# First group of input projections computed ahead of the norm's rstd, scaled on its way out of the bank

**Profiler page.** How to read it: one execution, slowest core, us unless ns; L and a number is a source line. 1 busy time by engine, 2 the same in 40 slices (tenths; PEclk the granted TensorE clock), 3 DMA queues, 4 the chain that set the end, 5 groups by cost and what they waited for, 6 DMA issues and landing times.

```text
span 753.2 us, 9727 instructions
## 1 busy us (share of the span) xinstructions
PE 668.7 (89%) x4004; PEld 361.9 (48%) x4004; DVE 246.9 (33%) x466; ACT 119.1 (16%) x206; POOL 40.5 (5%) x69
## 2 busy tenths in 40 slices
PE   0999997558689799999999999999999999999994
PEld 0888886436344544434434444354344343443531
DVE  7984679966963601101101111011011110110113
ACT  2123420005501401001001010010010100100102
POOL 2250004320000000000000000000000000000000
PEclk9999999668889899999999999999999999999998
DMA  8944306005102649699999999999999999999921
GB/s 330 384 150 178 110 5 236 18 13 213 57 1 65 224 194 423 272 379 417 422 420 422 421 421 422 421 422 422 422 421 422 421 423 422 422 422 422 421 110 57
DMA packets 32298, 223.02 MB, mean 296 GB/s; under 512 B 3600, under 2 KB 3728, under 8 KB 6288
## 3 DMA queue, kind: packets, MB, share of 16 engines
q1 hardware_dynamic: 32272, 222.65, 72.5%
HBM read 221.59 MB, written 1.05 MB: 296 GB/s over the span
## 4 chain that ended last, share of the span: by engine, by line
PE 79%; DVE 16%; ACT 2%; issue 1%; DMA 1%; SPq 0%; ACTq 0%; DVEq 0%
PE banks L958 30%; PE banks L993 15%; PE banks L600 9%; PE banks L930 8%; PE banks L937 8%; PE banks L812 3%; DVE spread L1466 2%; DVE spread L1752 1%; PE banks L978 1%; DMA xs<-in_xT 1%; DVE spread L1478 1%; DVE spread L1479 1%; DVE spread L1472 1%; DVE spread L1473 1%; PE banks L716 1%
## 5 line engine op out<-in xcount | busy, mean ns | idle before, releaser
L958 PE MATMUL banks<-ring,spread 128*64 128x512 f32 x992 | 219.2, 594 | 1.2 <-ACT spread L1231 1.2
L958 PEld LDWEIGHTS banks<-ring,spread 128*64 128x64 f32 x992 | 75.9, 137 | 139.1 <-issue 137.8
L993 PE MATMUL banks<-ring,spread 128*64 128x512 f32 x512 | 113.4, 595 | 11.5 <-DVE spread L1752 11.5
L1730 DVE TENSOR_TENSOR spread<-kept_hq,work 128x256 f32<-128x256 f32 x33 | 13.9, 421 | 218.4 <-PE banks L958 212.7
L600 PE MATMUL banks<-xs,ring 128*128 128x256 f32 x352 | 80.6, 388 | 5.5 <-DVE xs L1330 5.5
L993 PEld LDWEIGHTS banks<-ring,spread 128*64 128x64 f32 x512 | 41.0, 137 | 73.6 <-issue 58.7
L600 PEld LDWEIGHTS banks<-xs,ring 128*128 128x128 f32 x352 | 67.5, 194 | 17.9 <-issue 8.8
L1750 DVE TENSOR_TENSOR spread<-banks,spread 128x512 f32<-128x512 f32 x16 | 16.9, 1058 | 150.2 <-PE banks L958 150.2
L937 PE MATMUL banks<-spread 128*128 128x512 f32 x128 | 59.2, 606 | 1.2 <-ACT spread L1243 1.2
L930 PE MATMUL banks<-spread,sml 128*128 128x128 f32 x256 | 52.2, 286 | 2.2 <-DVE flag_i L1737 2.2
L1231 ACT COPY spread<-banks 128x512 f32<-128x512 f32 x32 | 17.2, 589 | 212.2 <-PE banks L930 212.2
(11 more groups left out here) (370 smaller groups left out, 529.4 us busy)
## 6 DMA issues: line engine op xcount, KB each, us to landing
ring<-in_w_up SPq DMA_DIRECT2D x64, 1024.0 KB, 11.0
ring<-in_w_down SPq DMA_DIRECT2D x64, 1024.0 KB, 8.7
ring<-in_w_gate SPq DMA_DIRECT2D x60, 1024.0 KB, 11.4
ring<-in_w_in SPq DMA_DIRECT2D x11, 1024.0 KB, 18.9
spread<-in_w_out SPq DMA_DIRECT2D x1, 4096.0 KB, 13.9
early<-in_w_gate SPq DMA_DIRECT2D x2, 1024.0 KB, 6.3
xs<-in_xT SPq DMA_DIRECT2D x2, 512.0 KB, 5.8
xs<-in_x SPq DMA_DIRECT2D x1, 1024.0 KB, 5.0
```

The lines of the kernel that those rows point to most:

```text
L958: m_ = mm(bank[64 * ab:64 * ab + 64, :], xg[:, c, 64 * ab:64 * ab + 64], (extra_w(u, ab) if extra else unit_w(u, ab))[:, cc * 512:(cc + 1) ...
L993: m_ = mm((d0, d1)[n][64 * ab:64 * ab + 64, :], hT[:, c, 64 * ab:64 * ab + 64], unit_w(u, ab)[:, cc * 1024 + n * 512:cc * 1024 + (n + 1) * ...
```

**Old kernel.**

| | us |
|---|---|
| median of three runs (lowest to highest) | 755.58 (754.53 to 757.5) |
| the profiled execution: its time / its span | 754.86 / 753.2 |
| busy in the span: TensorE matmuls, VectorE, ScalarE, GpSimd | 668.7, 246.9, 119.1, 40.5 |
| rstd ready for VectorE | 15.2 |
| VectorE begins and ends the eight slices | 19.11 to 23.24 |
| TensorE's projections 0, 1 and 2 | 19.74 to 42.51 |
| the sine of S5's angles done (ScalarE) | 19.7 |
| TensorE's head sums begin (line 636) | 44.6 |

**Reference program.**

```python
def rms_norm(x, w, eps=RMS_EPS):
    xf = x.astype(jnp.float32)
    y = xf * lax.rsqrt(jnp.mean(xf * xf, axis=-1, keepdims=True) + eps)
    return (y * w.astype(jnp.float32)).astype(x.dtype)
...
    for l in range(DEPTH):                    # DEPTH = 1, SEQ = 256, D_MODEL = 1024
        hn = rms_norm(h, norm1_w[l])
        proj = hn @ w_in[l]                   # 11 groups of 256 columns
        hq, hf, hi, hg, su, rw, lg, lx = jnp.split(proj, _splits(COL_SIZES), axis=-1)
...     # four mixers (HGRN2, S5, RWKV-7, RG-LRU), output projection, residual
...     # then 32 SwiGLU experts behind a two-level router, and a final norm
```

**Change tried.** VectorE first writes the input times the norm's weight, without rstd, to a free part of the ring of weights (`x_plain`), and group 0 multiplies from there. The matmul that sums the squares stands behind the first block of group 0, and ScalarE takes over the squares of the second half of the input. Group 0 is taken from its bank by VectorE with a multiplication by rstd, where ScalarE copied it. The reduction of S5's angles now stands behind the eight scaled slices and behind that multiplication, and the mixing of "wag" ahead of the first half of the tables.

```diff
--- before.py
+++ after.py
@@ -328,6 +328,7 @@
 
         wo = spread[:, :].rearrange("p (c n) -> p c n", c=DC)
         xT_t = xs[:, :].rearrange("p (c t) -> p c t", c=DC)
+        x_plain = ring[:, 22528:24576].rearrange("p (c t) -> p c t", c=DC)
         hN = xs[:, :].rearrange("p (b d) -> p b d", b=TB)
         cosT = spread[:, 0:2048].rearrange("p (j t) -> p j t", j=S5_T)
         sinT = spread[:, 2048:4096].rearrange("p (j t) -> p j t", j=S5_T)
@@ -584,9 +585,6 @@
             mm = pe.matmul
             pe.wait_ge(consts, 1)
 
-            pe.wait_ge(sq_dve, 1)
-            i = mm(ps[2][:, 0:SEQ], ones[:, :], w(0)[:, 0:SEQ], start=True, stop=True)
-            i.then_inc(ms_mm, 1)
             AR = w(0, 2).rearrange("p (m r t) -> p m r t", m=NM, r=2)
 
             def project(g, b):
@@ -595,10 +593,10 @@
                     if g >= 2:
                         pe.wait_ge(proj_kept, g - 1)
                 for c in range(DC):
-                    if g == 0 and b == 0:
-                        pe.wait_ge(xn_ready, c + 1)
+                    if g <= 1 and b == 0:
+                        pe.wait_ge(xn_ready, DC * g + c + 1)
                     i = mm(ps[g % 2][:, b * SEQ:(b + 1) * SEQ], win(g)[:, c, b * P:(b + 1) * P],
-                           xT_t[:, c, :], start=c == 0, stop=c == DC - 1)
+                           (x_plain if g == 0 else xT_t)[:, c, :], start=c == 0, stop=c == DC - 1)
                 if b == NB - 1:
                     i.then_inc(proj_mm, 1)
 
@@ -616,6 +614,9 @@
 
             for g in range(8):
                 project(g, 0)
+                if g == 0:
+                    pe.wait_ge(sq_dve, 1)
+                    mm(ps[2][:, 0:SEQ], ones[:, :], w(0)[:, 0:SEQ], start=True, stop=True).then_inc(ms_mm, 1)
                 if g == 7:
                     lru_gates()
                 project(g, 1)
@@ -1059,6 +1060,8 @@
             act.wait_ge(s_par, 16)
             A.activation(s5c[:, 0, :], pcs("ldt"), ACT.Exp).then_inc(s5_dt, 1)
             link(A.activation(col[:, 0:2], pcs("lam"), ACT.Exp, scale=-1.0))
+            act.wait_ge(s_x, 16)
+            A.activation(w(2, 2), xs[:, 1024:2048], ACT.Square).then_inc(sq_act, 1)
 
             def inv_sqrt(src, dst, eps_col, scale, ready):
 
@@ -1084,7 +1087,7 @@
             act.wait_ge(s5_th, 2)
             A.activation(ang, ang, ACT.Sin).then_inc(s5_trig, 1)
             tables(SIGM)
-            keep(0)
+            act.wait_ge(proj_kept, 1)
             keep(1)
 
             act.wait_ge(wag_mixed, 1)
@@ -1296,10 +1299,14 @@
                 link(ts(state[:, 0, 0, :], xor_f, float(2 ** (l + 1)), None, ALU.is_lt))
                 link(stt(lev[:, l, :], xor_f, float(2 ** l), state[:, 0, 0, :], ALU.is_ge, MUL))
             link(tt(lev[:, :, :], lev[:, :, :], m_strict[:, :].unsqueeze(1).broadcast_to([P, LEVELS, CH]), MUL), vconst)
-            dve.wait_ge(s_x, 16)
-            link(tt(w(2, 2), xs[:, 1024:2048], xs[:, 1024:2048], MUL))
-
-            dve.wait_ge(sq_act, 1)
+            dve.wait_ge(s_par, 16)
+            dve.wait_ge(s_x0, 16)
+            for c in range(DC):
+                if c == DC // 2:
+                    dve.wait_ge(s_x, 16)
+                link(ts(x_plain[:, c, :], xT_t[:, c, :], pc("norm1", c), None, MUL), xn_ready)
+
+            dve.wait_ge(sq_act, 2)
             link(tt(w(0, 2), w(0, 2), w(2, 2), ADD))
             link(tt(w(0), w(0), w(1), ADD))
             link(tt(w(0)[:, 0:SEQ], w(0)[:, 0:SEQ], w(0)[:, SEQ:2 * SEQ], ADD), sq_dve)
@@ -1320,14 +1327,17 @@
             for r in range(2):
                 link(tt(ang[:, r, :, :], ang[:, r, :, :], th.unsqueeze(2).broadcast_to([P, S5_T, 32]), MUL))
             link(ts(ang[:, 1, :, :], ang[:, 1, :, :], math.pi / 2, None, ADD))
-            af = ang.rearrange("p r j n -> p (r j n)")
-            reduce_angle(af, angk.rearrange("p r j n -> p (r j n)"))
-
-            link(ts(af, af, 3.141592, -3.141592, ALU.min, ALU.max), s5_th)
-
             dve.wait_ge(rstd1, 1)
             for c in range(DC):
                 link(stt(xT_t[:, c, :], xT_t[:, c, :], pc("norm1", c), rstd[:, :], MUL, MUL), xn_ready)
+            dve.wait_ge(proj_mm, 1)
+            link(tt(pads["wag"][:, :, 1:SEQ + 1], ps[0].rearrange("p (b t) -> p b t", b=NB),
+                    rstd[:, :].unsqueeze(1).broadcast_to([P, NB, SEQ]), MUL), proj_kept)
+
+            af = ang.rearrange("p r j n -> p (r j n)")
+            reduce_angle(af, angk.rearrange("p r j n -> p (r j n)"))
+
+            link(ts(af, af, 3.141592, -3.141592, ALU.min, ALU.max), s5_th)
 
             def trig_tables(j0, j1):
 
@@ -1348,6 +1358,15 @@
                 link(tt(tmp, *outer(cs, sn), MUL))
                 link(tt(sinT[:, j0:j1, :], sinT[:, j0:j1, :], flat_tmp, ADD))
 
+            def shift_mix(name, mu):
+
+                t = pads[name]
+                link(tt(w3(17), t[:, :, 0:SEQ], t[:, :, 1:SEQ + 1], SUB))
+                for b in range(NB):
+                    ins = stt(t[:, b, 1:SEQ + 1], w3(17)[:, b, :], pc("mu", mu + b), t[:, b, 1:SEQ + 1], MUL, ADD)
+                    link(ins, wag_mixed if name == "wag" and b == 1 else v_own)
+
+            shift_mix("wag", 6)
             dve.wait_ge(s5_trig, 1)
             trig_tables(0, 4)
             link(tt(s5c[:, 6, :], lr, lr, MUL))
@@ -1355,14 +1374,6 @@
             link(tt(s5c[:, 6, :], s5c[:, 6, :], s5c[:, 7, :], ADD))
             link(V.reciprocal(s5c[:, 7, :], s5c[:, 6, :]), s5_den)
 
-            def shift_mix(name, mu):
-
-                t = pads[name]
-                link(tt(w3(17), t[:, :, 0:SEQ], t[:, :, 1:SEQ + 1], SUB))
-                for b in range(NB):
-                    ins = stt(t[:, b, 1:SEQ + 1], w3(17)[:, b, :], pc("mu", mu + b), t[:, b, 1:SEQ + 1], MUL, ADD)
-                    link(ins, wag_mixed if name == "wag" and b == 1 else v_own)
-
             def cumulate(dst, src, length, s=v_own):
 
                 n = src.shape[1] // length
@@ -1372,8 +1383,6 @@
                          s if k == n - 1 else v_own)
 
 
-            dve.wait_ge(proj_kept, 1)
-            shift_mix("wag", 6)
             trig_tables(4, 8)
```

More of the change, by code:

```diff
@@ L1322, in _ @@
             link(ts(ang[:, 1, :, :], ang[:, 1, :, :], math.pi / 2, None, ADD))
+            dve.wait_ge(rstd1, 1)
+            for c in range(DC):
+                link(stt(xT_t[:, c, :], xT_t[:, c, :], pc("norm1", c), rstd[:, :], MUL, MUL), xn_ready)
+            dve.wait_ge(proj_mm, 1)
+            link(tt(pads["wag"][:, :, 1:SEQ + 1], ps[0].rearrange("p (b t) -> p b t", b=NB),
+                    rstd[:, :].unsqueeze(1).broadcast_to([P, NB, SEQ]), MUL), proj_kept)
             af = ang.rearrange("p r j n -> p (r j n)")
@@ L1326, in _ @@
             link(ts(af, af, 3.141592, -3.141592, ALU.min, ALU.max), s5_th)
-            dve.wait_ge(rstd1, 1)
-            for c in range(DC):
-                link(stt(xT_t[:, c, :], xT_t[:, c, :], pc("norm1", c), rstd[:, :], MUL, MUL), xn_ready)
             def trig_tables(j0, j1):
```

**After the run.** The edit cost 0.72% of the run time.

The changed kernel takes 760.51 us (median of 6 runs, 760.16 to 762.72), the kernel before 754.62 us in the same comparison: a ratio of 1.0072, 95% interval 1.0056 to 1.0089, so 5.9 us more. The profiled execution took 760.16 us, its span is 758.4 us against 753.2.

The account below looks back on a forecast made before the run. The prediction took TensorE and VectorE to bound the kernel, meeting at the head sums, with VectorE setting the end. From 755.6 us it added 3.0 for VectorE's delay and 1.5 for TensorE's slow pace: 760.1 us, range 756.5 to 763.0.

Parts of the forecast that it names:

- VectorE's delay: On VectorE up to the keys' squares that TensorE's head sums need: they end at 47.6 us, 3.0 later than before.
- the wait for rstd: On VectorE ahead of the scaled slices: free at about 15.8 us, it idles 2 us until rstd comes.
- the eight added products: On VectorE at the start, input times norm weight: 0.42 us each, 3.6 us with gaps.
- the product out of the bank: On VectorE after the slices: taking group 0 from its bank with a multiplication by rstd adds 0.7 us.
- an old wait: VectorE's 2.40 us wait for the input, forecast to take in about 1.8 us of the added products.
- a square of 1.23 us removed: On VectorE at the start: one square of 1.23 us leaves its list.
- rstd, forecast for 17.8 us: Near 17.8 us, since its matmul waits on TensorE behind eight matmuls of group 0 at the slow starting pace.
- The prediction's way to 756.9 us: Products take 0.3 us each, rstd arrives when VectorE is free, delay is 1.3 us, TensorE resumes at full pace; no separate chance.
- the clock's price: On TensorE behind its wait for the keys' squares: about 3 us at the slow pace, costing 1.5 us more.
- the idle time: TensorE idles some 10 us before the head sums, waiting for VectorE's squares.
- nothing gives the delay back: Behind the head sums, later work follows TensorE, which runs without a wait to 103 us, so the loss stays.

**Why the prediction was right.**

The time was forecast at 760.1 us, in a range of 756.5 to 763.0, and measured at 760.51. Against the runs of the kernel before in the same comparison the loss is 5.9 us (4.2 to 6.7 by the interval) and 5.3 us in the profiles; 4.5 was forecast. That the two times are only 0.4 us apart is partly luck: the forecast set out from 755.6 us, 1.0 us above the median of the kernel before in that comparison, and this makes up for a term that was 1.0 us too small.

- **The main cause of the loss is that the head sums wait for VectorE, and VectorE became later: 2.8 of the 5.3 us; the other 2.5 us is TensorE's clock behind the longer wait.** TensorE needs the squares of the keys for the head sums (sums over the partitions of each head) before it may go on to the fourth group of projections. Before the change both engines reached that point together (44.6 us). After it TensorE starts 9.1 us earlier, idles 11.14 us at that point, and VectorE arrives 2.9 us later. The lead is worth something only where VectorE is ready: with the second half of the sine and cosine tables moved behind the squares, the changed kernel took 753.29 us, and the same move without the change 756.25 us, the same as the kernel before (ratio 1.0008, 0.9995 to 1.0020).
- **VectorE's delay was forecast at 3.0 us and measured at 2.86, with its terms sized differently.** The prediction had VectorE reach the wait for rstd 0.3 us late because of the eight added products, idle there for 2.0 us, and then add 0.7 us for the product out of the bank. Its own terms (3.6 us added, 1.8 of it inside an old wait, a square of 1.23 us removed) give 0.6 us late and not 0.3; the end doesn't hang on it, as its sum goes on from rstd, forecast for 17.8 us and used at 18.00. Measured: VectorE reached the wait 0.5 us early, since the products took 3.07 us instead of the forecast 3.6 and no wait for the input was left among them; it idled 3.0 us, from 15.0 to 18.0, since the matmul that sums the squares stands behind eight matmuls at the slow starting pace and the change had put the reduction of the angles (3.6 us) behind the wait; the product out of the bank took 0.7 with its gap, and later rows ran 0.3 faster. The sum is -0.5 + 3.0 + 0.7 - 0.3 = 2.9 us. So the added work is balanced, and the wait for rstd is the net loss. The prediction's way to 756.9 us, by faster products, fails here: the products were faster than forecast, and VectorE only waited longer. With the angles put back ahead of the wait, and nothing else, the head sums start at 44.68 us as before the change, and the kernel takes 757.60 us, 2.9 less than the changed one.
- **The mis-sized term of the sum is the clock's price, forecast at 1.5 us and measured at 2.5 in that stretch.** That TensorE would resume slowly was right, and so was the idle time (some 10 us forecast, 11.14 measured). The granted clock falls to 0.50, which is 1.2 of 2.4 GHz, while TensorE idles, and stays there until about 52 us, some 5 us of work: 1.0 us more for the head sums and 1.5 for the projections behind them. The prediction took only 3 us at the slow pace. The Trainium skill (TensorE: Matmul & The Clock Gate, Part 1) says that "the default state is throttled, and activity releases the throttle". The pace in this trace agrees: 13 instructions in the 4 us from 12 us on and 21 in the next 4 at the start, though the granted clock reads 1.00 there, and 6 in 2 us at 0.50 and then 11 at 1.00 behind the wait. With TensorE kept busy by matmuls that nobody reads, the slow stretch is gone (1.12 and 13.81 us, as before the change) and the work at 108 us starts 2.2 us earlier; in the median only 1.0 us of that is left (759.55 us), and the intervals of the two kernels overlap.
- **That nothing gives the delay back held.** The changed kernel is 5.3 us behind the kernel before at 65, 108, 166 and 274 us.
- **The two parts are all of it up to 103 us.** With the angles ahead of the wait for rstd and TensorE kept busy, the changed kernel stands within 0.1 us of the kernel before there, and at 756.02 us at the end (ratio 1.0010, 0.9999 to 1.0021).
- **Open:** why some profiles lose 1.1 to 2.3 us between 161 and 201 us. From the same first to the same last instruction this stretch of small matmuls takes 34.9 us at a mean granted clock of 0.79 in four profiles (the kernel before, the changed kernel, the one with the angles put back, the one with the tables behind the squares), and 36.05 at 0.74, 36.51 at 0.73 and 37.21 us at 0.64 in the three with added matmuls. The loss goes with the clock. It isn't bound to the added matmuls, as the kernel before with the tables moved, which has none, took 36.25 us at 0.74. Whether it belongs to a kernel or varies from execution to execution, one profile of each can't tell.

**What to carry to other kernels.**

Starting one engine earlier pays only up to the next point where it waits for another. Look there first: if both arrive together in the profile, the lead turns into a wait unless the other engine's list is reordered as well. Then look at the point behind it: of the 2.6 us that a steady clock gave the changed kernel with the tables moved behind the squares, a new wait 15 us further on took 1.3 back. When a result that an engine waits for is made later, its independent work belongs ahead of the wait: here 3.6 us of angles behind it, instead of ahead, cost 2.9 us. And a new idle stretch of TensorE can cost more than its length, as here the work behind it started at half the clock and took 2.5 us longer.

**What the runs showed of the hardware.**

- An idle stretch of 3.59 us was as dear as one of 7.74 or 11.14 us: behind each, the head sums took 2.07 to 2.08 us instead of 1.09 to 1.13, and the 64 instructions of groups 3 and 4 took 15.35 to 15.42 us instead of 13.81. Behind a wait of 1.30 us the granted clock stayed at 1.00.
- At the start of the kernel the windows show a granted clock of 1.00 while matmuls run at the slow pace (13 instructions in 4 us from 12 us on, 21 from 16 us on, in the changed kernel). In that stretch the count of instructions tells the pace, not the clock's column.
- A gain of 2.2 us at 108 us, bought with a steady clock, left 1.0 us in the median, while one of 2.8 us from VectorE's order was left whole (2.9 us).
- The same 316 or 317 matmul instructions from 161 us on, with the same busy time of VectorE (20.5 us), took 34.9 us at a mean granted clock of 0.79 and 37.2 us at 0.64.
